# Norm scale rows through DRAM instead of identity products, with a split last product

## What was changed

The two scale rows are written from `GV` to scratch in DRAM when the loads for `out0B` begin, as 1024 single fp32 elements each, and read back before the loads of `in1` 0 and 1 as 4 KB on each of 128 partitions. The column copies, the identity products and the copies to `GROW` are gone. Besides, the end keys are turned inside `wo`, VectorE splits two `wo` slabs ahead of each half of the merge in place of four ahead of both, the last four slabs of `out1` are multiplied column half by column half, the squares of the first half start when it is done, and a small square root is put ahead of `out1`.

```diff
+    gain_rows = nc.dram_tensor("gain_rows", [2, D], fp32, kind="Internal")
...
+            if i == AT["out0B", 0]:
+                sp.wait_ge(sem("mod_set"), 1)
+                for b in range(2):
+                    sp.dma_start(bass.AP(gain_rows, b * D, [[1, P], [P, KT]]), GV[:, 1 + b, :],
+                                 allow_slow_non_contiguous=True).then_inc(sem("gain_stored"), 16)
+            if i in (AT["in1", 0], AT["in1", 1]):
+                b = i - AT["in1", 0]
+                sp.wait_ge(sem("gain_stored"), 32)
+                sp.wait_ge(*((sem("o_out"), 1) if b else (sem("xt_mm"), 1)))
+                sp.dma_start(GROW[b][:, :], bass.AP(gain_rows, b * D, [[0, P], [1, D]])).then_inc(sem(f"gain_in{b + 1}"), 16)
...
-        def gain_row(n, first):
-            pe.wait_ge(sem("gb_set"), n + 1)
-            for k in range(KT):
-                m = mm(B[first + k // 4][:, k % 4 * P:(k % 4 + 1) * P], GB[n][:, k, :], ident, start=True, stop=True)
-            m.then_inc(sem("grow_mm"), 1)
...
-        gain_row(0, 2)
...
-        pe.wait_ge(sem("o_out"), 1)
-        pe.wait_ge(sem("o_std"), 1)
-        for n in range(2 * NH):
-            m = transpose(B[4 + n // NH][:, n % NH * P:(n % NH + 1) * P], KK[:, n // NH, n % NH, :])
...
+                if n == 1 and u == 1:
+                    turn_end_keys()
...
-            if j == 4:
-                pe.wait_ge(sem("s_out"), 2 * NH)
-                gain_row(1, 6)
...
+        for k in range(FT - PARTS2):
+            ready(AT["out1", k])
             pe.wait_ge(sem("lt_lo"), k // 2 + 1)
+            last_product(0, k)
+            last_product(1, k).then_inc(slab_used, 1)
             if k == 1:
                 turn_hidden(PAIRS - 1)
+        for k in range(FT - PARTS2, FT):
+            ready(AT["out1", k])
+            pe.wait_ge(sem("lt_lo"), k // 2 + 1)
+            m = last_product(0, k)
+        m.then_inc(sem("first_half"), 1)
+        for k in range(FT - PARTS2, FT):
+            last_product(1, k).then_inc(slab_used, 1)
...
+        A(SQN[:, 0:1], SQN[:, 1:2], ACT.Sqrt, bias=EPS)
         for k in range(FT):
             high2(KT + 4 * PAIRS + k + LEAD2)
...
-        act.wait_ge(slab_used, USED[AT["out1", FT - 1]])
         for b in range(2):
+            act.wait_ge(*((slab_used, USED[AT["out1", FT - 1]]) if b else (sem("first_half"), 1)))
             squares(2, b, B[4 + b][:, :])
...
-        for m in range(PARTS2):
-            low2(m)
         for b in range(2):
+            low2(2 * b)
+            low2(2 * b + 1)
             k4 = slice(4 * b, 4 * b + 4)
             dve.wait_ge(slab_used, USED[AT["hgrn", 2 * b + 1]])
...
-        dve.wait_ge(sem("grow_out"), 2)
+        dve.wait_ge(sem("gain_in1"), 16)
```

More of the change, by code:

```diff
@@ L236, in mixer_kernel @@
     YO = place_next("YO", [P, D], fp32, y_b_at + 2 * SLAB)
-    GROW = [place("GROW1", [P, D], fp32, at=xw_at), place("GROW2", [P, D], fp32, at=gated_at)]
-    GB = [place("GB1", [P, KT, P], fp32, at=h_at + 5 * SLAB), place("GB2", [P, KT, P], fp32, at=acc_at)]
+    GROW = [place("GROW1", [P, D], fp32, at=xw_at), place("GROW2", [P, D], fp32, at=acc_at)]
+    gain_rows = nc.dram_tensor("gain_rows", [2, D], fp32, kind="Internal")
     MGhi = place("MGhi", [P, KT, OWN], fp32r, at=h_at + 6 * SLAB)
@@ L706, in product, with turn_end_keys @@
             return mm(out, x[1], w[0], start=False, stop=stop)
-        pe.wait_ge(sem("grow_out"), 2)
+        def turn_end_keys():
+            pe.wait_ge(sem("o_out"), 1)
+            pe.wait_ge(sem("o_std"), 1)
+            for n in range(2 * NH):
+                m = transpose(B[4 + n // NH][:, n % NH * P:(n % NH + 1) * P], KK[:, n // NH, n % NH, :])
+                if n % NH == NH - 1:
+                    m.then_inc(sem("ket_mm"), 1)
         for n in range(2):
@@ L719, in _ @@
                 m.then_inc(slab_used, 1)
-        pe.wait_ge(sem("o_out"), 1)
-        pe.wait_ge(sem("o_std"), 1)
-        for n in range(2 * NH):
-            m = transpose(B[4 + n // NH][:, n % NH * P:(n % NH + 1) * P], KK[:, n // NH, n % NH, :])
-            if n % NH == NH - 1:
-                m.then_inc(sem("ket_mm"), 1)
+                if n == 1 and u == 1:
+                    turn_end_keys()
         pe.wait_ge(sem("ket_out"), 2)
@@ L767, in _, with last_product @@
                     turn_hidden(j - 1)
-            if j == 4:
-                pe.wait_ge(sem("s_out"), 2 * NH)
-                gain_row(1, 6)
-        for k in range(FT):
-            i = AT["out1", k]
-            ready(i)
+        def last_product(n, k):
+            return product(B[4 + n][:, :], (LThi[:, k, :], LTlo[:, k, :]), parts(AT["out1", k], n, WIDE), k == 0,
+                           k == FT - 1)
+        for k in range(FT - PARTS2):
+            ready(AT["out1", k])
             pe.wait_ge(sem("lt_lo"), k // 2 + 1)
-            for n in range(2):
-                m = product(B[4 + n][:, :], (LThi[:, k, :], LTlo[:, k, :]), parts(i, n, WIDE), k == 0, k == FT - 1)
-            m.then_inc(slab_used, 1)
+            last_product(0, k)
+            last_product(1, k).then_inc(slab_used, 1)
             if k == 1:
                 turn_hidden(PAIRS - 1)
+        for k in range(FT - PARTS2, FT):
[5 more added lines that the diff above has]
+            last_product(1, k).then_inc(slab_used, 1)
     @block.scalar
@@ L946, in _ @@
         A(ORS[:, :, :], four_own(4), ACT.Sqrt, bias=EPS).then_inc(sem("o_std"), 1)
[L948 to L953, removed]
         def high2(m):
@@ L986, in _ @@
                 squares(0, m // 4, B[2 + m // 4][:, :])
[L987 to L992, removed]
+            if m == 5:
+                for b in range(2):
+                    act.wait_ge(sem("ket_mm"), b + 1)
+                    A(KET[:, NH * b:NH * b + NH, :], B[4 + b][:, :].rearrange("p (a b) -> p a b", b=P), ACT.Copy)\
+                        .then_inc(sem("ket_out"), 1)
+        root(0)
         high2(KT + LEAD2)
@@ L1010, in _ @@
                     high2(KT + 4 * j + u + LEAD2)
-                if u == 1 and j == 5:
-                    gain_row(1, 6)
                 if u == 2 and j:
@@ L1335, in _ @@
             dve.wait_ge(sem("level_out"), lev + 1)
[L1338 to L1342, removed]
         dve.wait_ge(sem("o_sq"), 1)
@@ L1374, in _ @@
                 .then_inc(sem("mg_lo"), 1)
-        gain_columns(1)
         def gained(n, b, first):
@@ L1460, in _ @@
                 hidden_low(PAIRS - 1)
-        dve.wait_ge(sem("grow_out"), 4)
+        dve.wait_ge(sem("gain_in2"), 16)
         for b in range(2):
```

## The computation

```python
def rms_norm(x, gain):
    y = xf * lax.rsqrt(jnp.mean(xf * xf, axis=-1, keepdims=True) + EPS)
    return (y * gain.astype(jnp.float32)).astype(x.dtype)
...
    x = x + 0.5 * g1 * rms_norm(swiglu(h, ffn_w_in[0], ffn_w_out[0]), norm_post[0])
...
    x = x + g2 * rms_norm(m, norm_post[1])
    h = rms_norm(x, norm_pre[2]) * (1.0 + sc3) + sh3
    x = x + 0.5 * g3 * rms_norm(swiglu(h, ffn_w_in[1], ffn_w_out[1]), norm_post[2])
    return x, s_f, s_b
```

## Where the time went without the edit

| what | value |
|---|---|
| time, median of 3 | 721.66 us |
| profiled execution | 721.84 us, span 719.7 us on core 0 |
| the other cores' spans | 713.3 to 718.3 us |
| busy share PE, DVE, ACT, POOL | 96%, 64%, 41%, 15% |
| chain that ended last | PE 90%, DMA 4%, DVE 4%, ACT 1% |
| queue q1 (slabs) | 42048 packets, 153.37 MB |
| queue q10 (small tables) | 288 packets, 0.14 MB, 0.1% of 16 engines' span |
| `RAW<-slabs` landing, median | 5.4 us |

### Profiler output for the unedited kernel

The page is one execution under the profiler, slowest core; times in us unless marked ns, Lnnn a source line. Parts: engine busy times, 40 slices in busy tenths (PEclk is TensorE's granted clock), DMA queues, the critical chain, the costliest instruction groups (busy, mean ns, idle before and its releaser), DMA issues.

```text
span 719.7 us, 9788 instructions; the slowest of 8 cores (713.3 to 719.7 us)
## 1 busy us (share of the span) xinstructions
PE 688.5 (96%) x3990; PEld 595.1 (83%) x3990; DVE 457.8 (64%) x588; ACT 294.2 (41%) x386; POOL 110.1 (15%) x48
## 2 busy tenths in 40 slices
PE   5689999999999999999999999999999998899995
PEld 3337888888888888899999999988888997788884
DVE  3703677766666757254478846648725559998995
ACT  4314232222222223233345345433331346778873
POOL 0123444344544444100000000000000000000000
PEclk7779999999999999999999999999999999999999
DMA  8973484767657567465569647894411049799992
GB/s 247 314 219 133 146 281 173 274 209 233 221 218 262 179 243 224 143 204 178 188 197 309 205 155 230 288 347 174 147 58 59 1 126 309 255 315 336 322 357 85
DMA packets 42380, 154.13 MB, mean 214 GB/s; under 512 B 4704, under 2 KB 4960, under 8 KB 42336
## 3 DMA queue, kind: packets, MB, share of 16 engines
q1 hardware_dynamic: 42048, 153.37, 63.9%
q10 hardware_dynamic: 288, 0.14, 0.1%
HBM read 152.45 MB, written 1.05 MB: 213 GB/s over the span
## 4 chain that ended last, share of the span: by engine, by line
PE 90%; DMA 4%; DVE 4%; ACT 1%; issue 0%; SPq 0%; DVEq 0%; ACTq 0%
PE B L391 12%; PE B L393 12%; PE B L392 12%; PE B L399 7%; PE B L521 6%; PE B L522 6%; PE B L523 6%; PE B L704 4%; PE B L706 4%; PE B L705 4%; DMA RAW<-slabs 4%; PE B L588 2%; PE B L587 2%; PE B L589 2%; PE B L417 2%; PE B L426 1%
## 5 line engine op out<-in xcount | busy, mean ns | idle before, releaser
L795 ACT ACTIVATE W_hi<-RAW 128x1024 fp32r<-128x1024 f32 x104 | 110.0, 1057 | 176.1 <-DMA RAW<-slabs 69.0
L391 PE MATMUL B<-Hhi,W_hi 128*128 128x512 f32 (+1 forms) x392 | 150.7, 384 | 0.4 <-issue 0.4
L393 PE MATMUL B<-Hhi,W_lo 128*128 128x512 f32 (+1 forms) x392 | 149.5, 381 | 0.0
L392 PE MATMUL B<-Hlo,W_hi 128*128 128x512 f32 (+1 forms) x392 | 149.1, 380 | 0.0
L365 POOL TENSOR_TENSOR W_lo<-RAW,W_hi 128x1024 fp32r<-128x1024 f32 x44 | 109.9, 2500 | 180.1 <-ACT W_hi L795 180.1
L1071 DVE SCALAR_TENSOR_TENSOR ACC<-RAW,SILU,ACC 128x512 f32<-128x512 f32 x98 | 110.8, 1131 | 3.0
L1138 DVE TENSOR_TENSOR W_lo<-RAW,W_hi 128x1024 fp32r<-128x1024 f32 x60 | 73.4, 1224 | 49.3 <-ACT W_hi L795 48.8
L521 PE MATMUL B<-MID,W_hi 128*128 128x256 f32 x352 | 100.1, 284 | 0.0
L522 PE MATMUL B<-MID,W_hi 128*128 128x256 f32 x352 | 99.6, 283 | 0.0
L523 PE MATMUL B<-MID,W_lo 128*128 128x256 f32 x352 | 99.6, 283 | 0.0
L1361 DVE TENSOR_TENSOR W_lo<-RAW,W_hi 128x1024 fp32r<-128x1024 f32 x74 | 88.1, 1222 | 7.5 <-ACT W_hi L961 5.4
(11 more groups left out here) (213 smaller groups left out, 898.8 us busy)
## 6 DMA issues: line engine op xcount, KB each, us to landing
RAW<-slabs SPq DMA_DIRECT2D x274, 512.0 KB, 5.4
RAW<-z_slabs SPq DMA_DIRECT2D x8, 512.0 KB, 11.9
X<-xT SPq DMA_DIRECT2D x4, 512.0 KB, 9.4
TAB<-tables SPq DMA_DIRECT2D x1, 896.0 KB, 7.5
LVL<-tables SPq DMA_DIRECT2D x1, 896.0 KB, 12.0
S<-state_in SPq DMA_DIRECT2D x1, 512.0 KB, 9.3
state_out<-SOUT SPq DMA_DIRECT2D x1, 512.0 KB, 13.7
y<-YO SPq DMA_DIRECT2D x2, 256.0 KB, 2.6
```

Of the source, the lines that this page charges most:

```text
L391: mm(out, wh, hi, start=k == 0, stop=False)
L392: mm(out, wh, lo, start=False, stop=False)
L393: m = mm(out, wl, hi, start=False, stop=k == KT - 1)
L795: A(Whi[n % PARTS][:, :], raw(SPLIT[n])[:, :], ACT.Copy).then_inc(sem("w_hi"), 1)
```

## Timing with the edit

Change in run time: +0.71%.

The changed kernel took 727.48 us (median of 4 runs) beside 721.7 us for the kernel before: the ratio is 1.0071, 95% interval 1.0045 to 1.0097. It is slower, by 0.7%. The profiled span is 725.4 us, on core 7.

What follows compares the result with a forecast made beforehand. From the mixer's end TensorE was taken to bound the kernel, with a few stretches where VectorE ends last. Terms: 1.8 + 0.35 + 1.3 - 0.55 - 0.2 - 0.5 = 2.2 us saved, forecast 719.4 us, range 717.5 to 722.0.

Steps and rivals of the forecast that it cites:

- 2048 small pieces cost some 5 us of the DMA, under the slack of the ring: At out0: single-element writes in the slabs' queue, about 40 ns each, take 5 us; six slab buffers leave some 9 us.
- the way to slower: At out0A: writes costing four times the estimate stall TensorE, giving 727 us; slower by over 0.2% in all had 0.14.
- The second set of identity products: In the middle of `in1`, where TensorE never idles: all of its 1.79 us goes.
- The first set, ahead of the statistics product: It costs 1.79 us, but the next product waits for a square ending 0.7 us later: about 1.1 us go.
- Two splits ahead of each half of the merge: VectorE's sum stays (4.63 us for four slabs); the stall only moves from the start of `wo` to its third slab.
- The keys turned inside `wo`: `wo` reads its second half about 1.2 us earlier, then takes the turned keys, 0.9 us; 0.35 us gain counted there.
- The end, 1.3 us saved by the table load less 0.55 and 0.2 us for the halves and the delayed split: Tail loses a 1.28 us table load; TensorE waits about 0.55 us for splits; the load before `out1` delays one 0.2 us.
- 0.5 us for slabs that come late at the end: In `in1` and `out1`, DMA at 99.6%: TensorE, coming 2 us earlier, may wait for the last slabs; 0.5 us taken off.

## Review

### Why the prediction was wrong

Forecast was 719.4 us, 2.2 us faster; measured was 727.48 us, 5.8 us slower. Times in this section are device medians, or medians over the eight cores of a stretch of the trace; the sum from the first product of out0A to the end was 415.9 us before and 422.8 us after.

**The main cause.** The two scale rows are written to scratch as 2 x 1024 single fp32 elements, neighbours in DRAM, in the middle of out0A. These 8 KB took 13 to 19 us to land, and for most of that time the DMA moved next to nothing else; a weight slab landed after 16.2 us and not 5.6 us, the ring of six slab buffers ran dry, TensorE waited 4.7 us on the slowest core and 0.2 to 5.6 us on the others, and its granted clock fell to as little as 0.51 behind the wait. The stretch over out0A and out0B went from 127.4 to 133.9 us. The kernel before with these stores alone added, read by nobody, had 134.9 us there and took 730.12 us; the changed kernel with 32 bytes per piece (its scales then in the wrong order, all else equal) had 127.4 us on every core and took 721.97 us.

**The step that failed: 2048 small pieces cost some 5 us of the DMA, under the slack of the ring.** The price, 40 ns a piece, was taken from another queue's small packets, loads of some 500 bytes each, and for pieces that are side by side in DRAM it was too low: the stores took 13 to 19 us, not 5 us, which is more than the ring could bridge. The slack of 9 us was an estimate that no run measured. The prediction did name this as the way to slower, with four times the price and 727 us, and gave it 0.14 with all other ways. That 727 us came out is in part luck, since a price by piece is not what holds. It is not the number of pieces: 2048 pieces of 32 bytes, from the same place in the kernel, landed in 2.4 us and left out0 at 127.4 us. It is not the size either: 2048 elements of 4 bytes set 64 bytes apart landed in 4.5 us and cost nothing. Nor is it the order in the queue: issued by GpSimd, in a queue of their own, the stores still held the slabs up (134.5 us, 730.92 us). What costs is that elements of 4 bytes are written side by side, packed into 4 KB of DRAM per store; whether the distance or the small stretch of DRAM does it stays open. The Trainium skill, "DMA: Bandwidth & Descriptors", section "Specifications", says that a transfer below 512 bytes makes the DMA engine read, modify and write. As a price by size that rule does not fit here: both fast forms are below 512 bytes as well, at 2.4 and 4.5 us. Reads and writes of shared bytes that wait for one another would fit, but that is argued and was not shown.

**The second set of identity products, that makes the second scale row inside `in1`, is 1.8 us saved: right.** The stretch went from 64.4 to 62.6 us.

**The first set, ahead of the statistics product, is 1.1 us saved: right.** From the end of out0 to the statistics product it went from 149.2 to 148.2 us.

**Two splits ahead of each half of the merge only move VectorE's stall: right.** With this order and the keys put back behind `wo`, the stretch from the statistics product to the residual was 33.6 us, as before.

**The keys turned inside `wo` cost 0.9 us, of which 0.35 us are left as a gain: wrong.** The prediction expected a stretch 0.75 us longer than before; it was 1.2 us longer, because, by the timeline, ScalarE now waits for the keys and copies them, 1.09 us, ahead of two slab splits that VectorE needs before the norm. Nor did the prediction see what stood in the gap behind `wo`. There the keys had been free work for TensorE in the time it waited anyway, and they broke it up into waits of 1.0 and 1.4 us. Without them it waits 3.8 us in one piece, and on six of eight cores the 16 matmuls behind it run at a fallen clock (0.53 granted in the window they lie in, core 7) and take 3.4 us and not 2.2 us. With the 32-byte stores in and the keys put back both are gone: 2.0 us of the sum, and a kernel of 718.48 us, ratio 0.9958 (0.9943 to 0.9973). Its scales are in the wrong order, so a right kernel of that time is not shown. The Trainium skill, "TensorE: Matmul & The Clock Gate", section "What's actually happening", says that an idle array falls back to 1.2 GHz and that activity releases it; the traces here agree, 0.51 and 0.53 granted behind waits of 5.5 and 3.8 us.

**The end, 1.3 us saved by the table load less 0.55 and 0.2 us for the halves and the delayed split: right as far as it goes.** With the new order alone (rows still made by identity products) `out1` took 0.9 us longer and what follows it 1.5 us less. But a term was missing: in the kernels that take the rows from DRAM, what follows `out1` is shorter by another 1.0 us (6.5 us), because the last store of the output lands after 2.1 us and not 3.1 us. Why it does stays open.

**0.5 us for slabs that come late at the end: right in kind, too small in the changed kernel.** Once `in1` is 1.8 us shorter, the end differs from core to core, 37.6 to 39.8 us with the 32-byte stores. ScalarE waits for slabs there (7.3 us in 14 waits on core 7 of the changed kernel, which has them land after a median of 15.9 us from 675 to 700 us; 13.0 us before). The stretch of `out1`, 31.1 us where no slab is late, was 32.8 us in the changed kernel and 31.6 us with the 32-byte stores: 1.7 and 0.5 us.

Sum without the stores' cost: the medians with the 32-byte stores are -1.0 us (first set), +1.2 us and +1.2 us (keys and clock), -1.6 us (`in1`) and -1.0 us (the end), together -1.2 us, and the whole stretch had -1.1 us.

### What to carry to other kernels

A transpose through DRAM by single elements is not priced by its bytes or its descriptors: here neighbouring 4-byte writes kept nearly every DMA of the core still for some 17 us, where the same elements 64 bytes apart landed in 4.5 us. So spread them or write whole pieces; to do it where no loads are due would help as well, but that was not tried. Work that fills a wait for another engine is free there, and here it kept the clock up besides: before moving it, see what is left in the gap and what the helper engines are made to wait for. And where the start of a kernel varies by more than the effect, compare stretches core by core; medians of the device time could not tell 1 us here. The stretches could: over eight cores they are equal to a few tenths of a us as long as no load is late.

### What the runs showed of the hardware that was not expected

- Two stores of 1024 elements of 4 bytes each, side by side in DRAM, took 20.6 us to land (12.5 to 20.9 us by core); as many pieces of 32 bytes 2.4 us (2.4 to 3.1 us); as many elements of 4 bytes at a distance of 64 bytes 4.5 us (3.3 to 6.3 us).
- Such a store slows loads in another queue too: slabs landed after a median of 13.6 us on a core where GpSimd had issued it.
- A wait of 3.8 us in one piece let TensorE's clock fall to its lower level on seven of eight cores (3.4 us for the 16 products on six of them, 2.5 us on one, 2.2 us on the last); two waits of 1.0 and 1.4 us with products between them did not, on any core, in any of the five profiled kernels that have them.
- The last 256 KB store of the output landed after 2.9 to 3.6 us in every kernel that does not read the rows back from DRAM, and after 2.1 to 2.4 us in the four that do, though nothing else was moving. The cause is open.
